# Scoring an indexer's queries in tiles of 32 queries x 4 heads over causal key spans, with three steps of other work moved

### Which function is being tuned?

```python
proj = rmsnorm(x, norm_g) @ w_in                      # one projection; cut into sb_q, sb_k, ... iq, ik, iw
# group A: stick-breaking attention, 8 heads x 128, strictly causal
# group B: sparse attention; the indexer picks its keys (16 heads x 64, 1024 tokens)
q_i = partial_rope(iq.reshape(B, S, 16, 64), positions)
k_i = partial_rope(ik.reshape(B, S, 1, 64), positions)[:, :, 0, :]
w_i = iw * (IDX_HEADS ** -0.5)
rel = relu(einsum('btid,bsd->btis', q_i, k_i) * idx_scale)
score = einsum('btis,bti->bts', rel, w_i)
score = where(key_pos <= q_pos, score, -inf)
_, sel = lax.top_k(score, 256)                        # then softmax attention over the 256 keys
...
x = x + concat([o_sb, o_dsa]) @ w_out ; return rmsnorm(x, final_g)
```

### What was edited?

- A score step now takes 32 queries and 4 heads as its 128 rows, and of the keys only the first 256, 512, 768 or 1024, whichever the 32 queries can see. It is still 16 steps: 4 groups of heads, 4 ranges of queries. The head weights are laid out to match by way of DRAM, and the columns of `iw` are reordered on the way in.
- VectorE sums each range in a tile of its own. The four tiles go to DRAM and come back as four parts by query (`index_parts`), the unseen keys blanked with zeros; two additions on VectorE (one of them the mask's), one on GpSimd and one more on VectorE ahead of the rounds join them in `work`.
- The last step of the key rotation (`("keys", 2)`) stands two pieces ahead of the last fold's end; both halves of the indexer queries are turned and split at piece `first + 1`.
- The rounds per chunk are changed; their sum stays 32.

```diff
+INDEX_GROUPS = IDX_HEADS // REP
+INDEX_STEPS = [(g_, i_) for g_ in range(INDEX_GROUPS) for i_ in reversed(range(RANGES))]
+IW_MOVED = 16 * (1 + REP)
+SUMS_STORED, SUMS_MOVED = IW_MOVED + 16 * RANGES, IW_MOVED + 2 * 16 * RANGES
+HEADS_JOINED = len(INDEX_STEPS) + 3
+
+def index_head(h, g):
+
+    return IDX_HEADS // 2 * (g // 2) + 2 * h + g % 2
...
-    tables = ([("pos", 0, 7.0)] + [("trig", n, 1.3) for n in range(TRIG_STEPS)] + [("turn", 0, 2.0), ("keys", 0, 7.0), ("keys", 1, 4.0), ("keys", 2, 5.0)])
+    tables = ([("pos", 0, 7.0)] + [("trig", n, 1.3) for n in range(TRIG_STEPS)] + [("turn", 0, 2.0), ("keys", 0, 7.0), ("keys", 1, 4.0)])
...
+    out[END["fold", FOLDS - 1] - 2] = [("keys", 2)]
     out[END["fold", FOLDS - 1] + 1] = [("keys", 3)]
     out[END["direct", FOLDS - 1]] = [("double", 0)]
     first, last = PIECE_NO[WU.index(("rows", STORED - 1, 0)), 0], END["rows", ALONE]
-    out[first + 1], out[first + 2] = [("queries", 0)], [("queries", 1)]
+    out[first + 1] = [("queries", 0), ("queries", 1)]
...
-ROUNDS_AT = [1, 2, 3, 3, 3, 2, 3, 3, 3, 2, 1, 2, 2, 2, 0, 0]
+ROUNDS_AT = [2, 2, 3, 2, 3, 2, 3, 2, 3, 3, 1, 2, 2, 2, 0, 0]
...
+JOIN_AT = ALONE_END + 8
 SPLIT_X_AT = {ALONE_END + 10: 0, ALONE_END + 14: 1}
...
+            index_parts = alloc(indexed, "index_parts", [P, REP, SEQ])
...
+        index_sums = [few[:, 0:TILE_KEYS], few[:, TILE_KEYS:3 * TILE_KEYS], some[:, 0:3 * TILE_KEYS], work[:]]
+        iw_tiles = own_ang[:, 0:INDEX_GROUPS * RANGES]
...
+        def step_keys(n):
+
+            return TILE_KEYS * (INDEX_STEPS[n][1] + 1)
+
+        def of_tiles(n):
+
+            half = IDX_HEADS // 2
+            return q_parts[:, n * half:(n + 1) * half, :].rearrange("p t (h q) -> p h t q", h=REP)
+
+        def of_heads(n):
+
+            return rel[n][:].rearrange("p s n -> p (s n)").rearrange("p (h t q) -> p h t q", h=REP, q=TILE_Q)
...
-                elif kind == "keys" and n == 3:
-                    pool.wait_ge(trig_out, 32)
-                    pool.wait_ge(key_step, 4)
-                    pool.dma_start(work[:], a["causal"]).then_inc(causal_in, 16)
+
+            def move_indexer_weights():
+                pool.wait_ge(iw_ready, 1)
+                pool.wait_ge(trig_step, TRIG_STEPS)
+                pool.dma_start(iw_nat, iw[:]).then_inc(moved, 16)
+                pool.wait_ge(moved, 16)
+                for h in range(REP):
+                    dst = iw_tiles[TILE_Q * h:TILE_Q * (h + 1), :].rearrange("q (i g) -> q i g", i=RANGES)
+                    src = iw_nat[:, INDEX_GROUPS * h:INDEX_GROUPS * (h + 1)].rearrange("(i q) g -> q i g", i=RANGES)
+                    pool.dma_start(dst, src).then_inc(moved, 16)
+
+            def store_index_sums():
+
+                pool.wait_ge(head_summed, len(INDEX_STEPS))
+                pool.wait_ge(moved, IW_MOVED)
+                for i in range(RANGES):
+                    pool.dma_start(index_nat[:, bias_cols(i)], index_sums[i]).then_inc(moved, 16)
+                pool.dma_start(relus[1][:], a["causal"]).then_inc(causal_in, 16)
+                for i in range(RANGES - 1):
+                    at = TILE_KEYS * (i + 1)
+                    blank = a["blank"][:, 0:REP * (SEQ - at)].rearrange("q (h n) -> q h n", h=REP)
+                    pool.dma_start(index_parts[TILE_Q * i:TILE_Q * (i + 1), :, at:SEQ], blank).then_inc(causal_in, 16)
+
+            def load_index_sums():
+
+                pool.wait_ge(moved, SUMS_STORED)
+                for i in range(RANGES):
+                    dst = index_parts[TILE_Q * i:TILE_Q * (i + 1), :, 0:TILE_KEYS * (i + 1)]
+                    pool.dma_start(dst, index_nat[:, bias_cols(i)].rearrange("(h q) n -> q h n", h=REP)).then_inc(moved, 16)
+
+            def join_last_two():
+
+                pool.wait_ge(moved, SUMS_MOVED)
+                pool.wait_ge(causal_in, 16 * RANGES)
+                second, third = (index_parts[:, h, :] for h in (2, 3))
+                nc.gpsimd.tensor_tensor(second, second, third, ALU.add).then_inc(ones_set, 1)
...
+                if p == END["fold", FOLDS - 1]:
+                    move_indexer_weights()
+                if p == ALONE_END + 1:
+                    store_index_sums()
+                if p == ALONE_END + 2:
+                    load_index_sums()
+                if p == ALONE_END + 5:
+                    join_last_two()
...
-                    heads = slice(n * IDX_HEADS // 2, (n + 1) * IDX_HEADS // 2)
-                    nc.scalar.activation(q_parts[:, heads, :].rearrange("p h s -> p (h s)"),
-                                         rel[n][:].rearrange("p s n -> p (s n)"), ACT.Copy).then_inc(q_hi_made, 1)
+                    nc.scalar.activation(of_tiles(n), of_heads(n), ACT.Copy).then_inc(q_hi_made, 1)
                 elif kind == "head":
                     act.wait_ge(scored, n + 1)
                     if n >= 2:
                         act.wait_ge(head_summed, n - 1)
                     else:
                         act.wait_ge(fold_stored[0], 16 * FOLDS // 2)
-                    nc.scalar.activation(relus[n % 2][:], rel[n % 2][:].rearrange("p s n -> p (s n)"),
+                    nc.scalar.activation(relus[n % 2][:, 0:step_keys(n)], rel[n % 2][:].rearrange("p s n -> p (s n)")[:, 0:step_keys(n)],
                                          ACT.Relu).then_inc(relued, 1)
...
-                    act.wait_ge(scored, IDX_HEADS)
-                    act.wait_ge(head_summed, IDX_HEADS)
+                    act.wait_ge(head_summed, len(INDEX_STEPS) + 1)
...
+                else:
+                    act.wait_ge(head_summed, HEADS_JOINED)
...
             def sum_head(n):
+                g_, i = INDEX_STEPS[n]
                 dve.wait_ge(relued, n + 1)
-                if n:
-                    dve.wait_ge(head_summed, n)
-                else:
-                    dve.wait_ge(causal_in, 16)
-                    dve.wait_ge(iw_ready, 1)
-                nc.vector.scalar_tensor_tensor(work[:], relus[n % 2][:], iw[:, n:n + 1], work[:],
-                                               ALU.mult, ALU.add).then_inc(head_summed, 1)
+                if n == 0:
+                    dve.wait_ge(moved, IW_MOVED)
+                    dve.wait_ge(trig_out, 32)
+                total, rel_n = index_sums[i], relus[n % 2][:, 0:step_keys(n)]
+                weight = iw_tiles[:, INDEX_GROUPS * i + g_:INDEX_GROUPS * i + g_ + 1]
+                if g_ == 0:
+                    nc.vector.tensor_scalar(total, rel_n, weight, None, ALU.mult).then_inc(head_summed, 1)
+                    return
+                dve.wait_ge(head_summed, n - RANGES + 1)
+                nc.vector.scalar_tensor_tensor(total, rel_n, weight, total, ALU.mult, ALU.add).then_inc(head_summed, 1)
+
+            def join_heads():
+
+                first, second = (index_parts[:, h, :] for h in (0, 1))
+                dve.wait_ge(moved, SUMS_MOVED)
+                dve.wait_ge(causal_in, 16 * RANGES)
+                nc.vector.tensor_tensor(work[:], first, relus[1][:], ALU.add).then_inc(head_summed, 1)
+                dve.wait_ge(head_summed, len(INDEX_STEPS) + 1)
+                nc.vector.tensor_tensor(work[:], work[:], second, ALU.add).then_inc(head_summed, 1)
+
+            def join_rest():
+
+                dve.wait_ge(ones_set, 4)
+                dve.wait_ge(head_summed, len(INDEX_STEPS) + 2)
+                nc.vector.tensor_tensor(work[:], work[:], index_parts[:, 2, :], ALU.add).then_inc(head_summed, 1)
...
-                    dve.wait_ge(head_summed, IDX_HEADS)
+                    dve.wait_ge(head_summed, HEADS_JOINED)
...
+                if p == JOIN_AT:
+                    join_heads()
...
             split_out, attend_rest = sparse_heads.vector(dve)
+            join_rest()
...
-                    for s in range(SEQ // HALF):
-                        toks = slice(s * HALF, (s + 1) * HALF)
-                        nc.tensor.matmul(rel[n % 2][:, s, :], q_parts[:, n, :], k_hi[:, toks], start=True, stop=False)
-                        mm = nc.tensor.matmul(rel[n % 2][:, s, :], q_parts[:, n, :], k_lo[:, toks], start=False, stop=True)
+                    g_, i = INDEX_STEPS[n]
+                    tile = q_parts[:, RANGES * g_ + i, :]
+                    for s in range(0, step_keys(n), HALF):
+                        toks = slice(s, min(s + HALF, step_keys(n)))
+                        to = rel[n % 2][:, s // HALF, 0:toks.stop - s]
+                        nc.tensor.matmul(to, tile, k_hi[:, toks], start=True, stop=False)
+                        mm = nc.tensor.matmul(to, tile, k_lo[:, toks], start=False, stop=True)
                     mm.then_inc(scored, 1)
...
+    iw = iw[:, [index_head(h, g) for h in range(REP) for g in range(INDEX_GROUPS)]]
```

(30 more changed lines are left out.)

### What does the profiler show before the change?

The page is one execution under the profiler, slowest core; times in us unless marked ns, Lnnn a source line. Parts: engine busy times, 40 slices in busy tenths (PEclk is TensorE's granted clock), DMA queues, the critical chain, the costliest instruction groups (busy, mean ns, idle before and its releaser), DMA issues.

```text
span 623.5 us, 8629 instructions; the slowest of 8 cores (614.6 to 623.5 us)
## 1 busy us (share of the span) xinstructions
PE 594.3 (95%) x3201; PEld 505.3 (81%) x3201; DVE 455.9 (73%) x664; ACT 323.1 (52%) x514; POOL 58.8 (9%) x74
## 2 busy tenths in 40 slices
PE   8999999999999999999898999999999999989993
PEld 6888867788777778999787989998988889968772
DVE  4999286777666783652668878679999998487884
ACT  6886375686566672142246647432332133566862
POOL 0100020000000001032010000000020204211000
PEclk8999999999999999999999999999999999999997
DMA  7795589998999999779362156319836662198782
GB/s 249 215 286 182 198 245 298 279 303 251 301 299 296 277 267 292 254 244 266 99 207 71 52 148 212 123 47 251 249 104 188 213 203 82 47 301 295 208 267 67
DMA packets 44281, 131.52 MB, mean 211 GB/s; under 512 B 5056, under 2 KB 13520, under 8 KB 43984
## 3 DMA queue, kind: packets, MB, share of 16 engines
q1 hardware_dynamic: 39776, 116.34, 61.3%
q0 software_dynamic: 4176, 14.50, 6.9%
q10 hardware_dynamic: 288, 0.14, 0.1%
HBM read 117.00 MB, written 13.17 MB: 209 GB/s over the span
## 4 chain that ended last, share of the span: by engine, by line
PE 57%; DVE 17%; DMA 10%; issue 9%; ACT 3%; POOL 1%; SPq 1%; ACTq 0%; POOLq 0%; DVEq 0%
PE acc L1475 7%; PE acc L1476 7%; PE acc L1478 6%; DVE work L1371 3%; PE acc_own L1484 3%; DVE best L1369 3%; PE acc_own L1486 3%; PE acc_own L1485 3%; PE acc L1659 3%; PE acc L1658 3%; PE acc L1657 3%; DVE w_lo L1151 3%; DVE s_x_lo L1358 2%; PE acc_own L1670 2%; DMA keys_other<-proj 2%
## 5 line engine op out<-in xcount | busy, mean ns | idle before, releaser
L1151 DVE TENSOR_TENSOR w_lo<-raw,w_hi 128x512 fp32r<-128x512 f32 x139 | 93.9, 689 | 55.9 <-ACT w_hi L895 55.2
L895 ACT ACTIVATE w_hi<-raw 128x512 fp32r<-128x512 f32 x139 | 86.2, 630 | 66.6 <-PE acc L1478 33.0
L1475 PE MATMUL acc<-y,w_hi 128*128 128x512 f32 (+3 forms) x240 | 86.8, 362 | 3.4 <-DVE w_hi L1148 2.0
L1476 PE MATMUL acc<-y,w_hi 128*128 128x512 f32 (+3 forms) x240 | 85.8, 358 | 0.0
L1478 PE MATMUL acc<-y,w_lo 128*128 128x512 f32 (+3 forms) x208 | 72.9, 350 | 0.0
L1657 PE MATMUL acc<-s_w_hi,s_x_hi 128*128 128x512 f32 (+1 forms) x192 | 67.0, 349 | 2.0 <-DVE s_x_lo L1358 2.0
L1484 PE MATMUL acc_own<-w_hi,own_hi 128*128 128x512 f32 x160 | 65.0, 407 | 1.8 <-DVE w_lo L1151 1.8
L1659 PE MATMUL acc<-s_w_hi,s_x_lo 128*128 128x512 f32 (+1 forms) x192 | 66.5, 347 | 0.0
L1658 PE MATMUL acc<-s_w_lo,s_x_hi 128*128 128x512 f32 (+1 forms) x192 | 66.4, 346 | 0.0
L1485 PE MATMUL acc_own<-w_lo,own_hi 128*128 128x512 f32 x160 | 63.4, 396 | 0.0
L1486 PE MATMUL acc_own<-w_hi,own_lo 128*128 128x512 f32 x160 | 63.3, 396 | 0.0
(11 more groups left out here) (346 smaller groups left out, 1207.8 us busy)
## 6 DMA issues: line engine op xcount, KB each, us to landing
raw<-in_w_own SPq DMA_DIRECT2D x54, 512.0 KB, 7.1
raw<-in_w_fold SPq DMA_DIRECT2D x16, 512.0 KB, 6.2
s_x_raw<-in_x_nat SPq DMA_DIRECT2D x16, 512.0 KB, 5.2
s_v_raw<-in_w_sbv SPq DMA_DIRECT2D x16, 512.0 KB, 5.8
raw<-in_w_out SPq DMA_DIRECT2D x16, 512.0 KB, 7.1
a_wo_raw<-in_w_out SPq DMA_DIRECT2D x16, 512.0 KB, 7.8
left<-in_w_own SPq DMA_DIRECT2D x15, 512.0 KB, 6.7
folded<-fold_out POOLq DMA_DIRECT2D x8, 768.0 KB, 7.0
```

What stands on the lines that cost most here:

```text
L895: nc.scalar.activation(w_hi[r][:, 0:width], src[:, cols], ACT.Copy).then_inc(hi_made, 1)
L1151: nc.vector.tensor_tensor(w_lo[r][:, 0:width], src[:, cols], w_hi[r][:, 0:width].bitcast(F32), ALU.subtract).then_inc(lo_made, 1)
L1475: nc.tensor.matmul(out, w_hi[r][:, cols], high, start=k == 0, stop=False)
L1476: mm = nc.tensor.matmul(out, w_hi[r][:, cols], low, start=False, stop=is_ik(p) and k == KT - 1)
```

### How long did it take before?

| | |
|---|---|
| time, median of 3 runs | 623.72 us (623.13 to 624.01) |
| profiled execution, its own time | 625.33 us |
| its span, slowest core (3) | 623.5 us |
| PE busy | 594.3 us, 95% |
| VectorE busy | 455.9 us, 73% |
| ScalarE busy | 323.1 us, 52% |
| GpSimd busy | 58.8 us, 9% |
| chain that ended last | PE 57%, VectorE 17%, DMA 10%, issue 9% |
| indexer sums on VectorE | 16 of 1285 ns, the last at 363.5 us |
| top-8 rounds on VectorE | 32 x (1225 + 1208 ns), 406.6 to 518.7 us |

### What happened to the run time?

Slower: a run takes 1.0% more time than it did.

The changed kernel takes 630.16 us (median of 4) against 623.66 us: a ratio of 1.0103, 95% interval [1.0085, 1.0120], that is 6.4 us slower where 8 us of gain were forecast.

What follows compares the result with a forecast made beforehand. The prediction took TensorE to bound the kernel where the change acts. Gains of 5.5 us from fewer columns and 1.5, 2 and 1 us from waits, together 10, less 2 us for joining, gave 623.7 - 8 = 615.7 us, range 611.5 to 620.5.

Steps and rivals of the forecast that it cites:

- TensorE bounds the kernel, and fewer columns shorten it: TensorE is busy 32.94 of 33.00 us during head scoring, so work it drops there shortens the kernel unless VectorE or transfers intervene.
- the smaller key spans: Indexer scoring over 5/8 of the columns: 24 of 64 matmuls' worth saved at 0.23 us each, 5.5 us gained.
- The three other changes remove waits worth 4.5 us: Moving the key rotation, queries' split and rounds shortens three TensorE waits, counted as gains of 1.5, 2 and 1 us.
- at the queries' split: TensorE's 2.6 us wait for the split of the indexer queries, of which 2 us were counted as gained.
- at the direct piece: TensorE's 1.9 us wait for a direct piece's split, standing behind the key rotation; 1.5 us were counted as gained.
- for the low part of x: TensorE's 2.0 us wait for x_lo during the rounds, of which 1 us was counted as gained.
- The cost of joining the partial sums: Extra transfers while row weights and first x chunks load, and the addition ahead of the rounds: 2 us taken off the gain.
- The forecast's strongest way to a slower kernel: 3.9 MB before the joining delay row weights; VectorE and TensorE stand over 10 us, giving 626 us; slower by over 0.2%: 0.08.

### Why was the prediction wrong?

**TensorE bounds the kernel, and fewer columns shorten it: right.** The forecast gave the smaller key spans 5.5 us. With only the three other changes (key rotation, queries' split, rounds) the kernel took 0.9896 [0.9851, 0.9942] of before; with the smaller spans as well, but with no joining of the partial sums, it took 0.9807 [0.9757, 0.9857]. The difference is 5.6 us. That it agrees so closely is in part luck, as the intervals are wider than such an agreement.

**The three other changes remove waits worth 4.5 us: right.** Alone they made the kernel 6.5 us faster, 3.6 to 9.3 by the interval, so 4.5 is not excluded. The single waits came out otherwise than counted: at the queries' split all of the 2.6 us left (2 were counted), at the direct piece 0.9 of 1.9 (1.5 counted), and for the low part of x 1.8 of 2.0 (1 counted).

**The cost of joining the partial sums, put at 2 us for the extra transfers and the late addition: the step that failed.** The changed kernel took 1.0103 of before and the same kernel without the store, the load, the zeros, the mask and the additions 0.9807: the joining costs 18.5 us there, more than the 12.1 us that the rest of the change gains. This is the main cause of the outcome, 6.4 us slower where 8 us of gain were forecast. Most of it comes with the transfers. With all of them but no addition the kernel took 1.0030, so the transfers cost 13.9 us. With the additions as well, and the waits of GpSimd and VectorE moved to later places, it took 1.0074, 2.7 us more, the less certain part, as the intervals of the two kernels overlap. Gain and loss then sum to -6.5 - 5.6 + 13.9 + 2.7 = +4.5 us; the changed kernel itself measured +6.4, and the two don't differ beyond their intervals.

The mechanism: 3.9 MB enter between 358 and 388 us, when the last row weights and the first chunks of x are on their way. The DMA engines are full (share 0.95 to 1.06 from 364 to 388 us), the row weights land after 20.5 us instead of 10.5, the load of the sums after 16.2, and that load can't begin until the store has landed, 10.3 us. TensorE then runs out of split weights: on the slowest core it waits 9.0 us between 350 and 430 us, where it waited 0.6 before.

**The clock, which the forecast left out, adds to the gap.** After the gaps the granted clock of TensorE is half, 0.50 from 396 to 404 us, and the mean of 372 to 412 us is 0.74; before, it was 1.00 on every core, and so it was with the joining left out. The Trainium skill, page "TensorE: Matmul & The Clock Gate", Part 1, has it as "the default state is throttled, and activity releases the throttle"; the trace agrees, the matmuls after the gap following by 0.43 us instead of 0.23. An estimate of its cost, from the windows of the changed kernel's slowest core: TensorE was busy 4.0 us at a mean clock of 0.61, 2.3 at 0.67, 7.7 at 0.50 and 8.0 at 0.60, which is 9.4 us of full-speed work not done. With the 9.0 us of waits, less the 0.6 that was there before, that makes 17.8 us, near the 18.5 that the joining costs; so about half of the loss is idle time and half is the slow clock behind it. No run had the one without the other, so this division is an estimate and not shown.

**The forecast's strongest way to a slower kernel was the right one, though any slower outcome had a chance of only 0.08.** It had the bytes between the last score and the joining hold up the row weights, and VectorE stand at the joining with TensorE behind it for over 10 us, which gave 626 us. Both happened in kind. VectorE's own stand was short, 2.5 us on the slowest core, and TensorE's waits were 9.0 us in all; by the estimate above the slow clock cost as much again, and that sum left it out too.

**What the trace of the changed kernel suggested first was not the main cause either.** It shows GpSimd standing 7.8 and 15.2 us at the store and the load with maskings behind it. With those waits put behind the maskings the kernel took 1.0074 of before, hardly less, and TensorE stood 7.4 of 8 us for another reason: ScalarE waited 14.4 us for the row weights. Queuing 1 MB of x behind the row weights, on top of that, gave about 1.9 us, within the noise. In the kernel with all transfers and no additions, leaving out the 1.3 MB of zeros and mask gave 3.2 us and moved the slowest core's wait to the load itself. What is late is the traffic, and the order of the work chooses which engine stands for it. What makes the remaining store and load cost 10.7 us, their bytes, the form of their rows or GpSimd's queue, is open. Whether the same bytes at an idle time would be free was not tried either: the memory that they fill is in use until the scoring ends.

### What carries over to other kernels?

A round trip through memory is priced by what is in flight with it, not by its bytes at the best rate: look at the DMA share of the stretch where it will land, and at how late the transfers beside it may come. When a wait in a trace is long, two runs belong together: one without the transfer gives the price of order and traffic together, and one that keeps the transfer and moves or drops the wait tells them apart. The wait that a trace shows need not be the one that binds: on the slowest core ScalarE's wait for the row weights was 0.4 us, and 14.4 once the others were moved out of its way. An idle gap of TensorE costs itself and the slow clock behind it, here by estimate about as much again.

### What did the runs show of the hardware?

- GpSimd and VectorE slowed each other at the joining. Of VectorE's two additions over 128x1024 the second took 3.25 us while GpSimd's addition of the same size ran (388.25 to 391.63 us, 3.38 us); the first, begun with GpSimd's, took its usual 1.23. With the waits moved, GpSimd's addition on the slowest core was over before VectorE's began; it took 2.35 us, and VectorE's second 1.22. The Trainium skill, page "GPSIMD Engine Reference", section "1. Specifications", says that GpSimd shares its interfaces to the on-chip memory with VectorE, with contention where VectorE reads two inputs from there; this trace agrees.
- Full DMA engines moved 239 to 253 GB/s from 372 to 388 us, at a share of 1.04 to 1.06, and 311 GB/s from 364 to 372 at 0.95; with all transfers and no additions the slowest core moved 358 GB/s from 388 to 392 us, at 1.06. A full share does not tell the rate.
- In one execution of the changed kernel the eight cores had mean clocks of 0.74 to 0.91 over 372 to 412 us and spans of 616.5 to 628.4 us, the span of 616.5 at 0.91 and that of 628.4 at 0.74. Before, all had 1.00 there and still spans of 614.6 to 623.5 us, so the cores' spans also differ without a gap.
